# Attention's input projection in two stages, an earlier first unit of the output weights, and the order of three copies in the score stage

**Profiler page.** How to read it: one execution, slowest core, us unless ns; L and a number is a source line. 1 busy time by engine, 2 the same in 40 slices (tenths; PEclk the granted TensorE clock), 3 DMA queues, 4 the chain that set the end, 5 groups by cost and what they waited for, 6 DMA issues and landing times.

```text
span 3020.6 us, 51098 instructions
## 1 busy us (share of the span) xinstructions
PE 2858.2 (95%) x15596; PEld 2569.8 (85%) x15596; DVE 2033.9 (67%) x3656; ACT 1197.3 (40%) x1579; POOL 658.8 (22%) x293
## 2 busy tenths in 40 slices
PE   6578999999999999999989899999999999999998
PEld 4437899999999888888879799999999988888886
DVE  3435499989898555555565548999989845555555
ACT  2234333334555333333342433333455533333333
POOL 0400155554434200000000005555443420000000
PEclk8779999999999999999999999999999999999999
DMA  7413578874777777777744344555477777777774
GB/s 248 164 63 91 170 223 234 227 222 128 209 207 204 227 225 225 225 225 225 225 132 125 98 115 156 165 166 161 137 209 208 204 222 225 227 223 226 223 227 130
DMA packets 477952, 569.90 MB, mean 189 GB/s; under 512 B 46584, under 2 KB 407316, under 8 KB 477844
## 3 DMA queue, kind: packets, MB, share of 16 engines
q1 hardware_dynamic: 477556, 568.43, 62.5%
q10 hardware_dynamic: 288, 0.13, 0.0%
HBM read 466.05 MB, written 102.37 MB: 188 GB/s over the span
## 4 chain that ended last, share of the span: by engine, by line
issue 66%; PE 19%; POOL 12%; SPq 2%; DMA 1%; DVE 0%; POOLq 0%; ACT 0%; ACTq 0%; DVEq 0%
PE PS L1187 17%; POOL ULO L688 11%; SPq L460 1%; POOL AR L675 0%; POOLq L685 0%; DMA RAW<-in_a_out_w_dram 0%; SPq L442 0%; POOL AR L680 0%; PE PS L1013 0%; PE PS L983 0%; PE PS L1015 0%; PE PS L1014 0%; POOL AR L682 0%; PE PS L1250 0%; DMA RAW<-in_peer_v_dram 0%
## 5 line engine op out<-in xcount | busy, mean ns | idle before, releaser
L688 POOL TENSOR_TENSOR ULO<-UT,UHI 128x1024 fp32r<-128x1024 f32 x256 | 627.9, 2453 | 1692.5 <-ACT UHI L843 1692.5
L1161 PE MATMUL PS<-HH,UHI 128*128 128x384 f32 x2048 | 701.3, 342 | 22.7 <-POOL ULO L688 22.7
L1163 PE MATMUL PS<-HH,ULO 128*128 128x384 f32 x2048 | 688.4, 336 | 0.0
L1162 PE MATMUL PS<-HL,UHI 128*128 128x384 f32 x2048 | 688.1, 336 | 0.0
L1514 DVE STREAM_TRANSPOSE UT<-URAW 128x1024 f32<-128x1024 f32 x256 | 567.5, 2217 | 161.4 <-ACT UHI L843 60.0
L1339 DVE TENSOR_TENSOR WLO<-RAW,WHI 128x1024 fp32r<-128x1024 f32 x322 | 394.6, 1225 | 241.5 <-ACT WHI L736 240.5
L843 ACT ACTIVATE UHI<-UT 128x1024 fp32r<-128x1024 f32 x256 | 271.2, 1060 | 719.1 <-PE PS L1163 681.9
L1187 PE MATMUL PS<-WHI,EHI 128*128 128x512 f32 x1536 | 473.8, 390 | 3.6 <-DVE WLO L1339 3.6
L1187 PE MATMUL PS<-WLO,EHI 128*128 128x512 f32 x1536 | 473.6, 389 | 0.0
L1187 PE MATMUL PS<-WHI,ELO 128*128 128x512 f32 x1536 | 473.2, 389 | 0.0
L1161 PEld LDWEIGHTS PS<-HH,UHI 128*128 128x128 f32 x2048 | 387.4, 189 | 37.1 <-issue 18.6
(11 more groups left out here) (179 smaller groups left out, 2726.6 us busy)
## 6 DMA issues: line engine op xcount, KB each, us to landing
URAW<-in_peer_u_dram SPq DMA_DIRECT2D x1024, 128.0 KB, 2.9
RAW<-in_peer_v_dram SPq DMA_DIRECT2D x256, 512.0 KB, 4.2
gelu_dram<-GEL SPq DMA_DIRECT2D x256, 192.0 KB, 1.9
AR<-gates_dram SPq DMA_DIRECT2D x128, 384.0 KB, 3.7
SIN_<-gelu_dram SPq DMA_DIRECT2D x256, 192.0 KB, 3.1
gates_dram<-AR SPq DMA_DIRECT2D x80, 512.0 KB, 3.6
MODR<-in_mod_w_dram SPq DMA_DIRECT2D x96, 256.0 KB, 3.4
RAW<-in_peer_wq_dram SPq DMA_DIRECT2D x32, 512.0 KB, 3.8
```

The costliest lines, as they stand in the source:

```text
L688: pool.tensor_tensor(ULO[k][:, :], UT[:, k, :], UHI[k][:, :].bitcast(F32), ALU.subtract).then_inc(s_ulo, 1)
L1161: nc.tensor.matmul(PS[:, k, 0:T], UHI[k][:, cols], HH[:, c_, :], start=c_ == 0, stop=False)
L1162: nc.tensor.matmul(PS[:, k, 0:T], UHI[k][:, cols], HL[:, c_, :], start=False, stop=False)
L1163: ins = nc.tensor.matmul(PS[:, k, 0:T], ULO[k][:, cols], HH[:, c_, :], start=False, stop=c_ == KC - 1)
```

**Old kernel.**

| what | value |
|---|---|
| time, median of 3 runs | 3024.88 us (3021.13 to 3025.38) |
| profiled execution: its own time, and its span in the trace | 3022.44 us, 3020.6 us |
| TensorE matmul busy | 2858.2 us (95%) |
| TensorE weight load busy | 2569.8 us (85%) |
| VectorE busy | 2033.9 us (67%) |
| ScalarE busy | 1197.3 us (40%) |
| GpSimd busy | 658.8 us (22%) |
| mean granted TensorE clock | 0.973 of full speed |
| TensorE's busy tenths in the first four of 40 slices of 75.5 us | 6, 5, 7, 8 (9 nearly everywhere behind them) |

**Computes.**

```python
def attn_pool_mixer(h, w_in, w_out, q_g, k_g, pool_w, pool_s, ctx_k=None, ctx_v=None):
    z = h @ w_in
    q = z[..., :ATTN_W]...; k = ...; v = ...          # 512, 128, 128 columns
    p = z[..., ATTN_W + 2 * KV_W:]                    # 512 columns, four pooling groups
    q = rms_norm(q, q_g)
    k = rms_norm(k, k_g)
    ...                                               # rotary, cached keys and values on the latent tokens
    a = block_attention(q, k, v)
    out = jnp.concatenate([a, pool_mixer(p, pool_w, pool_s)], axis=-1) @ w_out
    return out, k, v

def peer(h, wq, subkeys, U, V):                       # per block of 128 tokens
    q = (xb @ wq).reshape(PEER_BLOCK, PEER_HEADS, 2, PEER_DK)
    s = jnp.einsum("nhpk,pek->nhpe", q, subkeys)      # key scores
    ...                                               # top 16 of each half, top 16 of their sums: idx, g
    act = jax.nn.gelu(jnp.einsum("nhed,nd->nhe", U[idx], xb), approximate=False)
    return jnp.einsum("nhe,nhed->nd", g * act, V[idx])
```

**Modification.** The stage `kvp` becomes `kv` (keys and values) and `pl` (four pooling units). ScalarE begins the norm's squares once keys and values are copied; the pooling units are projected on TensorE behind `hm`, and their second pair of low parts stands inside VectorE's `rsqrt_step`. The small attention inputs are loaded ahead of the pooling weights, and the modulation products of row 3 (LATE0) move behind the rotary products. The first high and low part of `a_out` stand behind the third softmax batch in place of ahead of the norm. In the score stage the first two high parts of U come ahead of the copy of the key scores.

```diff
-STAGES = (("q", 4, 2), ("kvp", 6, 1), ("a_out", 8, 2), ("wq0", 16, 1), ("v0", 128, 1),
+STAGES = (("q", 4, 2), ("kv", 2, 1), ("pl", 4, 1), ("a_out", 8, 2), ("wq0", 16, 1), ("v0", 128, 1),
 ...
@@ SyncE
-            load_units("kvp", w_in, 512)
-            load_late_mod(LATE0[0], LATE0[-1] + 1)
-
+            load_units("kv", w_in, 512)
+            sp.wait_ge(s_mrow, EARLYB)
             sp.wait_ge(s_xe, KC)
             sp.dma_start(COS, k_cos).then_inc(s_att, 16)
 ...
             sp.dma_start(PW, pool_w[0, :, :, :].rearrange("g c d -> c g d")).then_inc(s_att, 16)
+            load_units("pl", w_in, 768)
+            load_late_mod(LATE0[0], LATE0[-1] + 1)
             w_o = a_out_w[0, :, :]
@@ ScalarE
             his("q", to_view(Z, "q", 0), fresh=True)
-            his("kvp", to_view(Z, "kvp", 4))
-            act.wait_ge(s_ev, 2 + 10)
+            his("kv", to_view(Z, "kv", 4))
+            act.wait_ge(s_ev, 2 + 6)
             mact.mark("zsq", nc.scalar.activation(ZS[:, :, :], Z[:, 0:5, :], ACT.Square))
+            hi("pl", 0, 1)
             mdve.wait(act, "var")
 ...
             mact.mark("vtok", nc.scalar.activation(VTOK[:, :, :], PS[:, 7, P:512].rearrange("p (a b) -> p a b", a=3), ACT.Copy))
+            pool_unit = to_view(Z, "pl", 6)
+            pool_unit(0, 0)
+            hi("pl", 1, 0)
+            pool_unit(1, 1)
+            hi("pl", 1, 1)
+            pool_unit(2, 0)
+            pool_unit(3, 1)
             mpe.wait(act, "ktok")
 ...
+                if b == 2:
+                    hi("a_out", 0, 0)
 ...
                 gelu_table()
-                copy_scores(0)
                 u_hi(0, 0)
                 u_hi(0, 1)
+                copy_scores(0)
@@ TensorE
-            project("kvp")
+            project("kv")
 ...
             mpe.mark("kv", ins)
-            for b in LATE0:
-                late_mod(b)
+            project("pl")
             mdve.wait(pe, "qn")
+            pe.wait_ge(s_ev, 2 + 10)
             mpe.mark("ktok", nc.tensor.transpose(PS[:, 0, 0:P], QN[:, 4, 0:P], IDENT[:, :]))
 ...
             mpe.mark("rot", ins)
+            for b in LATE0:
+                late_mod(b)
@@ VectorE
-            def rsqrt_step(y, v, t):
+            def rsqrt_step(y, v, t, beside=()):
 
                 own.do(V.tensor_tensor(t, y, y, ALU.mult))
-                own.do(V.tensor_tensor(t, t, v, ALU.mult))
+                own.mark(V.tensor_tensor(t, t, v, ALU.mult))
+                if beside:
+                    beside[0]()
+                own.wait()
                 own.do(V.tensor_scalar(t, t, -0.5, 1.5, ALU.mult, ALU.add))
-                own.do(V.tensor_tensor(y, y, t, ALU.mult))
+                own.mark(V.tensor_tensor(y, y, t, ALU.mult))
+                if beside:
+                    beside[1]()
+                own.wait()
 ...
             los("q", fresh=True)
-            los("kvp")
+            lo("kv", 0, 1)
             turn_row(2)
+            lo("pl", 0, 0)
+            lo("pl", 0, 1)
 ...
-            rsqrt_step(ZS[:, :, :], VAR[:, :, :], QN[:, :, :])
+            rsqrt_step(ZS[:, :, :], VAR[:, :, :], QN[:, :, :], (lambda: lo("pl", 1, 0), lambda: lo("pl", 1, 1)))
 ...
+                if b == 2:
+                    lo("a_out", 0, 0)
```

**Estimate beforehand.** The prediction took a chain, not an engine, to bound the kernel where the change acts first. Its terms, 21 us (norm) + 8 us (score heads) = 29 us, led from 3024.9 to about 2996 us, between 2985 and 3006.

**Effect.** The changed kernel takes 2982.43 us (median of 4 runs, 2980.34 to 2984.98) against 3023.01 us of the kernel before in the same comparison: 40.6 us less. The profiled execution took 2980.34 us, with a span of 2978.6; that of before had a span of 3020.6, 42.0 us more. It was the fastest of the four.

What follows compares the result with a forecast made beforehand.

Steps and rivals of the forecast that it cites:

- 21 us from attention's norm: Attention's norm: squares start 26.5 us earlier, some 23 us gained by the key transpose, about 2 given back; net 21 us.
- 8 us from the heads of the two score stages: Score stage heads, both layers: rounding ahead of the scores' copy readies GpSimd's low part sooner, 8 us for both.
- give some us more: Ahead of attention: a fuller TensorE may keep its clock up and gain some us more, not counted in the sum.
- some 4 us less: Score stage head, each layer: low part done about when the scores are, of 5.33 us TensorE idle; some 4 us less.
- 23 us were forecast: Key transpose in the norm: last pooling unit copied near 110 us, transpose before at 133.23; a gain of some 23 us.
- 2.5 us for two low parts: VectorE's chain in the norm: two low parts of 1.23 us now stand in it.
- The 2 us given back inside the softmax batches: Softmax batches: the output weight's first high and low parts, now inside them, give back about 2 us.
- The feared side: Softmax batches: late row 3 modulation loads make TensorE wait, about 3032 us; slower by over 0.2% had chance 0.03.

Runs made afterwards that it cites:

- the norm part alone: The changed kernel with the copy of the key scores put back ahead of the first two high parts of U: 2995.72 us, ratio 0.9915.

**Why the prediction was too cautious.**

The forecast was 2996 us (2985 to 3006), 29 us less, from two terms: 21 us from attention's norm and 8 us from the heads of the two score stages. Measured were 2982.43 us, 40.6 us less (39.0 by the ratio). The direction and the places of the gain were right; both terms were sized too small. Timed alone, the norm part brought 25.7 us (21 to 30) and the order of copies 11.5 (8 to 15), so each interval begins about at its forecast. Neither excess alone would have taken the time out of the range; the two together take it to the range's low end, and the measured median lies 2.6 us beyond.

**The main cause of the gain is the projection of the pooling units inside the norm.** The kernel before projected all six units ahead of the squares, which need none of the four pooling units. With the norm part of the change alone the kernel took 2995.72 us, 25.7 less; with the first output weights' parts moved alone, the pooling units staying ahead of the squares, 3011.56 us, 9.1 less. The difference, 16.6 us, is about the pooling units' four times 4.16 us of TensorE, now run while VectorE works on the norm; in the profiles of these two kernels the squares start 4.7 and 21.2 us behind the key unit's copy, 16.5 apart. The other 9.1 are ScalarE's wait for the output weights, which stood ahead of the last pooling unit's copy. The order of the three copies in the score stage alone brought 11.5 us (3009.53).

**The step that failed: TensorE's clock was put at nothing in the sum.** The forecast only remarked that a fuller TensorE ahead of attention may keep its clock up "and give some us more", and it priced the gap at the head of each score stage by its length alone.

At the score heads it took for each layer "some 4 us less", the idle time that the early rounding saves. That part came: TensorE idled 0.99 us in place of 5.33. But each head became 6.6 to 6.8 us shorter, 13.4 us in place of 8. In the kernel before, the granted clock had fallen from 2.4 to 1.2 GHz while TensorE idled, and the first tile of U ran with 0.32 us from one product to the next in place of 0.17. With the gap filled by products that nobody reads, and the order of copies left as it was, the clock stayed at 2.4 GHz, the next rounding came 2.3 and 2.5 us earlier, and the kernel took 4.2 us less (1.5 to 7). So a gap was priced by its length, where it also costs the slow products behind it: here 2.4 us on 4.3. The Trainium skill, "TensorE: Matmul & The Clock Gate", section "Why this matters for your kernels", warns that idle gaps between bursts of products throw the clock back to half; this trace agrees, with 1.00 ahead of the gap and 0.50 behind it.

In the norm the same term was missing behind the key transpose, TensorE's first product behind VectorE's steps: the rotary products took 2.32 us in place of 4.47, as TensorE came to them from the pooling units with its clock at 1.00 in place of 0.50. The ten products of the norm itself took 3.49 us at 1.00 in the changed kernel's profile, 5.19 at 0.67 in that of before; but with the norm part alone they took 5.07 at 0.68, so these 1.7 us were the luck of one execution.

**By the key transpose, 23 us were forecast and 24 to 26 came, with another wait ending last.** Counted from the key unit's copy, the transpose came 25.9 us earlier in the changed kernel's profile, and 24.3 with the norm part alone; the difference is the ten products just named. The forecast added 2.5 us for two low parts to VectorE's chain. But VectorE's six norm steps had taken 12.9 us because GpSimd's pooling sums ran beside them; now GpSimd starts when the steps are done, and they take 10.1 us, 12.2 with the two low parts inside. With GpSimd's sums alone started later in the kernel before, the steps took 10.1 us as well. So the low parts were paid for by the steps that they stand between. Little of that reached the transpose, as VectorE's chain was no longer the last: it ended at 103.11 us and the transpose waited until 106.08 for the last pooling unit. The shorter steps were worth about 1 us there, an estimate: the two steps ahead of the low part that the third pooling unit waits for (0.90 us) had taken 5.4 us and now take 4.3. By the first softmax maximum the gain is 27.7 us in the changed kernel, 25.7 with the norm part alone.

**The 2 us given back inside the softmax batches**, where the output weights' first high and low parts now stand, were about right, but are not isolated. In the changed kernel the fifth batch's maximum waits for the low part: it starts at 157.38, as the low part from 155.40 ends, 3.9 us behind the third batch's last step in place of 2.2. From the first maximum to the last batch's last step, the three kernels with these parts inside the batches took 74.0 to 76.2 us, and three kernels without any change in the norm or in attention 70.7 to 73.1; these differences carry the clock of the batches too, which went up and down between 0.50 and 1.00 in stretches of 6 us.

**The feared side did not come.** The forecast's way to end slower, near 3032 us (a figure that it worked out from no row), was that the late modulation loads keep TensorE waiting. The modulation products of row 3 run at 108.5 us, directly behind the rotary products, with their loads issued from 86.6 us; TensorE shows no wait for them.

About 1.3 us of the profiled difference were luck of the load at the start: the second query unit was rounded at 40.68 us in place of 41.81, ahead of any changed instruction, and 41.26 with the norm part alone.

**What to carry to other kernels.**

Ask of every wait at the head of a serial chain whether the chain needs what stands ahead of it; here four of six units, and a load of the next stage, were not needed, and moving them into the chain's idle engines brought 25.7 us. Price an idle gap of TensorE as its length and the slower products behind it, by looking at the spacing of the products on either side of the gap and at the granted clock in those stretches. And see which other engine works beside a chain before taking its instructions' durations over into the sum.

**What the runs showed of the hardware.**

In this kernel VectorE and GpSimd slowed each other while both worked on tiles in SBUF. In the kernel before, a GpSimd addition of 431 elements took 0.90 us while VectorE idled, and one of 429 elements 2.70 us beside VectorE's steps; against the run with GpSimd's sums started later, the steps stretched from 2.16 to 2.74 us and from 1.16 to 1.73. The Trainium skill, "SBUF — State Buffer", section "SBUF: two separate sides", has it that GpSimd and VectorE share a pair of ports, and that a VectorE instruction in a two-port mode, or one with two inputs in SBUF while GpSimd reads there, locks it for its whole length, as GpSimd's does, so that the other waits. That instructions on both sides grow while the other engine works agrees with it; the ports themselves no run here shows.

The clock is no constant of the program. Ahead of the norm's ten products TensorE idled 2.41 us in the changed kernel and 2.41 with the norm part alone, and the instructions up to there are the same; first the one, then the other:

```profile
83.40 3.49 PE L1064 MATMUL PS<-AR,HMEAN 128*128 128x384 f32 x10 [2.41 <-ACT AR L781]
```

```profile
84.24 5.07 PE L1064 MATMUL PS<-AR,HMEAN 128*128 128x384 f32 x10 [2.41 <-ACT AR L781]
```

In the one the granted clock stayed at 1.00, in the other it was 0.50 in the first 3 us of the products and 0.68 over all ten. With the output weights moved alone, the same idle time (2.42 us) was followed by 0.50 too. So a gap of 2.4 us cost half the clock for a while in two of these three profiles.
